# Sample attention in 38 products instead of 128, and a copy of cache rows moved to the last stage

## What was changed

New-token products of all 16 sequences become one product of 256 columns for each key head, read through a rearranged view, and start the sum in the bank; the cache products of the outputs stay one for each sequence and head. The denominators take their cache part in one product of 256 columns for each head, since the stationary matrix is the same for all sequences. So outputs take 2 + 32 products and denominators 2 + 2. The two copies of old cache rows are issued in the last block, after the output projection's last tile; stage A waits for the other stores of keys and values, and the last block for the copies.

```diff
--- before.py
+++ after.py
@@ -199,6 +199,7 @@
         wx_in = landed("wx_in", ["wx"])
         diag_set = signal("diag_set", ["w", "b", "diagW", "diagD"])
         dt_step = signal("dt_add", range(NTL))
+        kv_out = landed("kv_out", ["nkp", "nvp"] + [(w, l) for l in range(4) for w in ("k", "v")] + ["nks", "nvs"])
 
         def phase_A():
             A = Bump(arena, abf, [(O_X + 4224, O_X + 12672), (O_FREE, ARENA_WORDS), (O_SPARE, O_SPARE + 4736), (O_G + 6144, O_G + 8448)])
@@ -356,7 +357,6 @@
             wz_in = landed("wz_in", ["wz"])
             ck_in = landed("ck_in", ["ck"])
             vc_in = landed("vc_in", [0, 1])
-            kv_out = landed("kv_out", ["nks", "nvs", "nkp", "nvp"] + [(w, l) for l in range(4) for w in ("k", "v")])
             gz_out = [landed("gz%d_out" % s, [t for t in ZT if zn[t] % 3 == s]) for s in range(3)]
             sq = signal("n_square", HT)
             ms = signal("n_mean", HT)
@@ -453,8 +453,6 @@
 
                     for t in ZT[0:8]:
                         store_z(t)
-                    e.dma_start(out=nks[:, 0:124, :], in_=ck[:, 4:128, :]).then_inc(*kv_out.up("nks"))
-                    e.dma_start(out=nvs[:, 0:124, :], in_=cv[:, 4:128, :]).then_inc(*kv_out.up("nvs"))
                     sp.wait_ge(own, "kf", 15)
                     e.dma_start(out=nkp, in_=kf[0]).then_inc(*kv_out.up("nkp"))
                     e.dma_start(out=nvp, in_=vf[0]).then_inc(*kv_out.up("nvp"))
@@ -602,17 +600,21 @@
                             pe.wait_ge(vc_in, 1)
                             pe.wait_ge(s_msk, "n", 1)
                             pe.wait_ge(vkept, 16)
-                            for which in ("so", "sd"):
-                                wait_bank(pe, which)
-                                ov = bank(which)[:, 0:256].rearrange("p (s g l) -> p s g l", s=16, g=4)
-                                for s_ in range(16):
-                                    for kv in range(2):
-                                        lhs = vpad[0:64, kv, :] if which == "so" else onespad[0:64, kv, :]
-                                        e.matmul(ov[:, s_, :, :], lhsT=lhs, rhs=pnv[:, kv, :, :, s_], start=(kv == 0), stop=False)
-                                    for kv in range(2):
-                                        lhs = vcpad[:, s_, kv, :] if which == "so" else onespad[:, kv, :]
-                                        i = e.matmul(ov[:, s_, :, :], lhsT=lhs, rhs=pcv[:, kv, s_, :, :], start=False, stop=(kv == 1))
-                                i.then_inc(*filled.up(which))
+                            ov = bank("so")[:, 0:256].rearrange("p (s g l) -> p s g l", s=16, g=4)
+                            wait_bank(pe, "so")
+                            for kv in range(2):
+                                e.matmul(ov, lhsT=vpad[0:64, kv, :], rhs=pnv[:, kv, :, :, :].rearrange("p g l s -> p s g l"), start=(kv == 0), stop=False)
+                            for s_ in range(16):
+                                for kv in range(2):
+                                    i = e.matmul(ov[:, s_, :, :], lhsT=vcpad[:, s_, kv, :], rhs=pcv[:, kv, s_, :, :], start=False, stop=(s_ == 15 and kv == 1))
+                            i.then_inc(*filled.up("so"))
+                            ov = bank("sd")[:, 0:256].rearrange("p (s g l) -> p s g l", s=16, g=4)
+                            wait_bank(pe, "sd")
+                            for kv in range(2):
+                                e.matmul(ov, lhsT=onespad[0:64, kv, :], rhs=pnv[:, kv, :, :, :].rearrange("p g l s -> p s g l"), start=(kv == 0), stop=False)
+                            for kv in range(2):
+                                i = e.matmul(bank("sd")[:, 0:256], lhsT=onespad[:, kv, :], rhs=pc[:, kv * 256:(kv + 1) * 256], start=False, stop=(kv == 1))
+                            i.then_inc(*filled.up("sd"))
 
                     walk(hn, ht, q, k, v, blk, z, samp)
 
@@ -1964,12 +1966,15 @@
                         e.dma_start(out=xt[t % 2][0:rows], in_=xin[t * 128:t * 128 + rows, :]).then_inc(*x_in[t % 2].up(t))
                     sp.wait_ge(proj, 16, 1)
                     e.dma_start(out=nw3, in_=vecs[:, 2, :]).then_inc(*nw3_in.up("nw"))
+                    e.dma_start(out=nks[:, 0:124, :], in_=ck[:, 4:128, :]).then_inc(*kv_out.up("nks"))
+                    e.dma_start(out=nvs[:, 0:124, :], in_=cv[:, 4:128, :]).then_inc(*kv_out.up("nvs"))
                     for t in TS:
                         rows = rows_of(t)
                         sp.wait_ge(yt_set, t)
                         e.dma_start(out=yout[t * 128:t * 128 + rows, :], in_=yt[t % 2][0:rows]).then_inc(*y_out[t % 2].up(t))
                     sp.wait_ge(y_out[1], 15)
                     sp.wait_ge(y_out[0], 16)
+                    sp.wait_ge(kv_out, "nvs")
 
                 @block.tensor
                 def _(e):
```

## The program it belongs to

```python
def _sink_attend(q, k, v, mask, sinks):
    scale = HEAD_DIM_A ** -0.5
    s = jnp.einsum("bnqkgd,bnskd->bnkgqs", q, k).astype(jnp.float32) * scale
    s = jnp.where(mask[None, :, None, None], s, -jnp.inf)
    sk = jnp.broadcast_to(sinks.astype(jnp.float32).reshape(N_KV_A, Q_PER_KV, 1, 1), s.shape[:-1] + (1,))
    p = jax.nn.softmax(jnp.concatenate([s, sk], axis=-1), axis=-1)[..., :-1]
    return jnp.einsum("bnkgqs,bnskd->bnqkgd", p.astype(v.dtype), v)

def _swa_sample(q, k, v, k_buf, v_buf, sinks):
    ...
    kk = jnp.concatenate([k_buf, k], axis=1)
    vv = jnp.concatenate([v_buf, v], axis=1)
    ...
    o = _sink_attend(q[:, None], kk[:, None], vv[:, None], mask, sinks)
    return o.reshape(b, L, ATTN_WIDTH), kk[:, -WINDOW:], vv[:, -WINDOW:]
```

## The kernel as it stood

| | us |
|---|---|
| time, median of 3 runs | 1316.44 (1315.56 to 1317.98) |
| the profiled execution's time | 1313.27 |
| its span, slowest core | 1311.7 (cores 1300.4 to 1311.7) |
| TensorE products busy | 1170.5 (89%) |
| VectorE busy | 651.1 (50%) |
| ScalarE busy | 512.8 (39%) |
| mean granted clock, slowest core | 0.964 |

### Its profile

One profiled execution on the slowest core, in us unless ns is written; L12 is line 12 of the kernel. 1 busy time (PEld: TensorE's weight loads), 2 busy tenths in 40 slices (PEclk: granted clock), 3 DMA queues, 4 the chain that ended last, 5 costly groups with the idle time before them and its releaser, 6 DMA issues.

```text
span 1311.7 us, 24275 instructions; the slowest of 8 cores (1300.4 to 1311.7 us)
## 1 busy us (share of the span) xinstructions
PE 1170.5 (89%) x7869; PEld 645.9 (49%) x7978; DVE 651.1 (50%) x1178; ACT 512.8 (39%) x942; POOL 347.5 (26%) x472
## 2 busy tenths in 40 slices
PE   1789898789999886799999989999999999999985
PEld 0445555657777654344444444444444444444432
DVE  2556633378888877222222256243334435343357
ACT  1476524568888873312221245311111111211143
POOL 2217601101111120223322211423333232423342
PEclk9989978999999987799999999999999999999997
DMA  9447903024544466464031083404033140404023
GB/s 213 112 99 91 178 33 88 2 49 90 113 102 99 98 101 130 78 95 57 8 50 49 2 193 105 81 1 65 9 57 46 20 65 1 65 1 65 1 113 153
DMA packets 105935, 97.59 MB, mean 74 GB/s; under 512 B 28435, under 2 KB 87187, under 8 KB 105782
## 3 DMA queue, kind: packets, MB, share of 16 engines
q0 software_dynamic: 56272, 38.31, 22.1%
q1 hardware_dynamic: 49542, 57.73, 14.7%
HBM read 111.72 MB, written 24.43 MB: 104 GB/s over the span
## 4 chain that ended last, share of the span: by engine, by line
PE 53%; issue 2%; DVE 1%; DMA 1%; ACT 1%; POOL 0%; DVEq 0%; POOLq 0%; ACTq 0%; SPq 0%
PE bank L2045 17%; PE bank L2064 17%; PE bank L1986 4%; PE bank L1996 4%; PE bank L2001 4%; PE bank L2027 3%; PE bank L1991 2%; DMA arena<-xin 1%; DVE arena L2202 1%; PE bank L2014 0%; ACT arena L2140 0%; ACT arena L2112 0%; DVE arena L2165 0%; DVE arena L2175 0%; POOL arena L1952 0%
## 5 line engine op out<-in xcount | busy, mean ns | idle before, releaser
L2202 DVE TENSOR_TENSOR arena<-arena,bank 128x512 f32<-128x512 f32 (+1 forms) x272 | 185.7, 687 | 275.3 <-PE bank L2064 273.1
L2045 PE MATMUL bank<-arena 128*128 128x512 bf16 (+1 forms) x1256 | 235.2, 342 | 11.4 <-ACT arena L2112 10.0
L2064 PE MATMUL bank<-arena 128*128 128x512 bf16 (+1 forms) x1065 | 241.8, 382 | 1.4 <-issue 0.2
L2112 ACT ACTIVATE arena<-bank 128x512 bf16<-128x512 f32 (+1 forms) x160 | 83.2, 522 | 353.0 <-PE bank L2045 348.1
L2231 POOL TENSOR_TENSOR arena<-arena 128x512 bf16<-128x512 bf16 (+1 forms) x160 | 141.8, 891 | 281.0 <-ACT arena L2112 280.9
L2045 PEld LDWEIGHTS bank<-arena 128*128 128x128 bf16 x1280 | 108.8, 98 | 134.7 <-issue 14.6
L2064 PEld LDWEIGHTS bank<-arena 128*128 128x128 bf16 (+1 forms) x1088 | 107.1, 99 | 128.9 <-issue 6.7
L1266 PE MATMUL bank<-arena 128*128 128x256 bf16 x768 | 94.0, 277 | 5.5 <-PEq L429 4.1
L1266 PEld LDWEIGHTS bank<-arena 128*128 128x128 bf16 x768 | 75.3, 99 | 15.9 <-issue 5.9
L2238 POOL TENSOR_TENSOR arena<-arena 128x512 bf16<-128x512 f32 (+1 forms) x40 | 42.7, 1076 | 147.9 <-DVE arena L2155 109.7
L1277 PE MATMUL bank<-arena 128*128 128x256 bf16 x384 | 50.1, 272 | 20.6 <-ACT arena L1507 20.6
(11 more groups left out here) (225 smaller groups left out, 1699.8 us busy)
## 6 DMA issues: line engine op xcount, KB each, us to landing
arena<-xin SPq DMA_DIRECT2D x32, 512.0 KB, 5.4
arena<-sssm SPq DMA_DIRECT2D x16, 512.0 KB, 5.5
nss<-arena SPq DMA_DIRECT2D x16, 512.0 KB, 4.0
arena<-w_up POOLq DMA_DIRECT2D x8, 1024.0 KB, 10.6
arena<-w_down POOLq DMA_DIRECT2D x8, 1024.0 KB, 14.6
yout<-arena SPq DMA_DIRECT2D x16, 512.0 KB, 2.7
arena<-w_in POOLq DMA_DIRECT2D x9, 512.0 KB, 9.8
gzd<-arena SPq DMA_DIRECT2D x16, 256.0 KB, 2.5
```

Source lines behind the costliest of these rows:

```text
L2045: i = e.matmul(banks[6 + f % 2][:, 0:n], lhsT=wup[p % 2][:, kc, f * 128:(f + 1) * 128], rhs=hT[:, kc, c0:c0 + n], start=(kc == 0), stop=(k ...
L2064: i = e.matmul(banks[2 + m % 4][0:rows, :], lhsT=upT[k % 2][:, f, j0:j0 + rows], rhs=wdn[p % 2][:, f, half * 512:(half + 1) * 512], start= ...
L2112: e.activation(out=rl[f % 2][:, 0:n], in_=banks[6 + f % 2][:, 0:n], func=AF.Relu).then_inc(*rl_set.up(k, f))
L2202: e.tensor_tensor(out=x1[0:rows, t, hs], in0=x1[0:rows, t, hs], in1=banks[2 + m % 4][0:rows, :], op=ALU.add).then_inc(*x1_add.up(p, t, half))
```

## Forecast, written ahead of the run

Matrix products were taken to set the pace near the first stage's end, limited by their number. Products 7.0, clock 1.5, copies 1.5, less 0.5 for the last stage: 9.5 us off 1316.4, so 1307 us, range 1301 to 1312.

## Measured

The kernel now needs 1.0% less time.

The changed kernel takes 1305.91 us (median of 4 runs, 1303.85 to 1306.12), against 1316.32 us for the kernel before in the same series: a ratio of 0.9899, 95% interval 0.9864 to 0.9933. The plain quotient of these two medians is 0.9921, inside that interval. In the experiments some runs had one half of the chip at a lower clock, so times and ratios there are of undisturbed runs only. The profiled execution took 1303.85 us; its cores span 1291.5 to 1302.3 us, where those of before span 1300.4 to 1311.7 us.

What follows compares the result with a forecast made beforehand.

Steps and rivals of the forecast that it cites:

- The main cause: Near the end of the first stage (stage A), the sample's output and denominator products: shrinking this stretch gains 7.0 us.
- limited by the number of products: Sample's output and denominator products, first stage: 128 products in 10.28 us, 80 ns each although only 16 columns wide.
- The sum of the stretch: Output and denominator products in the first stage: 10.3 us falls to about 3.3 us, narrow and wide products together.
- The 32 narrow products: Products of 16 columns left in the stretch after the change: 80 ns each, 2.6 us.
- The six wide ones: Products of 256 columns in the changed stretch: 0.12 us each, priced from a neighbouring line, 0.7 us.
- The copies: First stage, a 4.25 us gap at slower clock: if from the cache-row copies' traffic, 4 us back; chance 0.4, counted 1.5.
- The clock behind the products: 31 gate products just behind the stretch take 8.70 us, later 6.85; of these 1.85 us, 1.5 counted back.
- The last stage: Copies now lie beside long products, and the kernel's end waits only for copies landed long before: 0.5 us loss.
- The feared way to a slower kernel: Last stage: copies delay weight or instruction loads, two or three gaps outweigh the gain, 1320 us; chance of slower 0.03.

## Afterwards

### Why the prediction was right, and where two of its steps were not

**The main cause.** The kernel went from 1316.32 to 1305.91 us, and the gain arose in stage A, which holds the sample's attention. Of the 10.94 us by which stage B, the next, now begins earlier (mean of the eight cores), 6.74 us come from the sample's output and denominator products, which took 10.02 us and now take 3.28 us. That was forecast as 7.0 us. Another 3.16 us come from a pause of TensorE ahead of those products and the slower clock behind it, which the two copies of cache rows had caused, and 0.87 us from the clock behind the products. With the products alone changed the kernel took 0.9935 of its time, with the copies alone moved 0.9971, with both 0.9899.

**The step that failed: "limited by the number of products".** The prediction put each of the 128 narrow products at 80 ns and kept that price for the 32 that stay. With all 128 kept and only sorted (and the copies moved), so that the 64-row products stand together and the 128-row products too, the stretch took 4.08 us. What was paid for was the alternation: a start that changes the number of rows came about 112 ns behind the one before, one that doesn't 45 ns in that kernel and 26 to 32 ns in the sorted one. The number of products is worth 0.8 us, the order about 5.9 us.

**The sum of the stretch was right by luck: two terms missed in opposite ways, by 1.7 us each.** The 32 narrow products were put at 2.6 us and take 0.9 us. The six wide ones were put at 0.7 us and take 2.4 us: two pairs on the new tokens take 1.01 us each, and the pair on the cache 0.40 us on the slowest core, where the clock had just fallen, and 0.23 us on cores at full clock, which is the price forecast. The pairs differ in rows and in their view (the new tokens' columns are read in steps of 16 elements). The 64 rows alone are not the reason: in the same trace four products of the prompt's attention, with 64 rows and 512 contiguous columns each, take 0.53 us in all (line 529; they run in two pairs, whose starts are 223 ns apart). That leaves the step, though no run changes it alone. The row priced from was a contiguous one. The clue on the narrow ones was in the trace before: 32 score products of 64 rows and 16 columns, all alike, start 1.01 us ahead of what follows, 32 ns each (158.67 to 159.68 us on the slowest core).

**The copies.** The prediction gave four chances in ten that a pause of some 4 us ahead of the products came from the copies' traffic, and counted 1.5 us. The mechanism was right and the size too small: the pause was on seven of eight cores, 1.89 us in the mean, and the gate projections behind it lost another 1.27 us to the slow clock, 3.2 us together. With the copies alone moved both are gone on all cores, and the kernel takes 1315.19 us against 1317.70 us in that series. With the copies left in place but cut into packets of 256 bytes, and not 63,488, the pause is gone too, so the bytes moved are not enough to cause it. That TensorE waited for its instructions, held up behind the long packets, fits the times of the instruction packets on every core but is not shown.

**The clock behind the products.** Counted 1.5 us back; 0.87 us came. The granted clock is a pair of levels, 1.2 and 2.4 GHz, and it still falls at or behind the end of the shorter stretch on five of the eight cores: the two tiles of gate projections there take 7.9 to 8.7 us on those and 6.8 to 7.0 us on the other three.

**The last stage.** Counted 0.5 us of loss from the copies there; there is none. From the first product of the MLP to the end the kernel takes 490.3 us before and 490.4 us after. The feared way to a slower kernel did begin, since the weights of the next pass landed 7 to 8 us later, but they weren't yet needed, and TensorE has no other wait there than before. The three stages in between took 1.3 us longer; the prediction had nothing for them, and no run shows a cause.

**The sum.** 9.5 us forecast, 10.4 us measured. In the profiled executions the cores end 9.6 us earlier on average. It is this close in part by luck, since errors cancel: the copies gave 1.7 us more than counted and the last stage 0.5 us more, the clock 0.6 us less, the products 0.3 us less, and the stages in between lost 1.3 us.

### What to carry to other kernels

Price small TensorE products from the distances between their starts, sorted by what comes before each: a mean over a mixed run hides what the change of shape costs, and putting products of equal row count together gave 5.9 of the 6.7 us here without removing one. Take the price of a wide product from a row with the same access pattern, not only the same number of columns. And a pause that the profile calls "issue" beside long DRAM-to-DRAM copies is worth a run with the copies elsewhere. Put them where nothing waits for DMA; very small packets ended the pause here too, but they held up the queue that issues them.

### What the runs showed of the hardware

- A change between 64-row and 128-row products took 102 to 124 ns from start to start, against 26 to 45 ns for like products of 16 columns.
- Two 64-row products of 256 columns, read in steps of 16 elements, start 439 ns apart; pairs of 64-row products with 512 contiguous columns start 223 ns apart.
- The two copies between DRAM tensors went out as one packet for each sequence, whose 124 rows are contiguous, 63,488 bytes, and such a packet took 2.4 to 7.7 us in stage A. The two copies paused TensorE by up to 4.3 us, and by up to 5.1 us with the products alone changed, though it waited for no data of theirs.
- In packets of 256 bytes the same copies blocked their queue instead: the next store took 5.40 us to issue, against 0.53 us.
- The same copies in the last stage fell between two instruction packets: on the slowest core these came at 800.9 and 829.1 us, the copy packets from 813.2 to 824.5 us.
